# HGRN's level products as tiles of 32 keys by 32 queries, merged once a level

## The chip, the cores and the metric

One Trainium2 chip, of which one core is used. The metric is the device time of one launch in microseconds (us), the median of the runs shown. Engines are named as the profile names them: PE is TensorE (PEld its weight loads), DVE is VectorE, ACT is ScalarE, POOL is GpSimd, SP is SyncE.

## What is computed

One inference step of a layer with two mixers (an SSD scan and an HGRN2 scan) and a feed-forward part, for 128 context tokens and 1024 latent tokens, 1152 in all. The change is in HGRN2, eight heads of 128 keys and 128 values:

```python
attn = jnp.einsum("bcihk,bcijhk,bcjhk->bcijh", qc, decay, kc)
o_intra = jnp.einsum("bcijh,bcjhv->bcihv", attn, vc)
contrib = jnp.einsum("bcjhk,bcjhv->bchkv", kc * jnp.exp(b[:, :, -1:] - b), vc)
starts, s_fin = _carry_chunk_states(chunk_decay, contrib, s0.astype(f32))
o_off = jnp.einsum("bcihk,bchkv->bcihv", qc * jnp.exp(b), starts)
o = (o_intra + o_off).reshape(bt, length, n_heads, vd)
```

`attn` needs a decay between each key and each query, separately for each of the 128 key components. It is run forward and backward and the two are added. Inputs and outputs are float32.

## The kernel before

All 1152 tokens are nine chunks of 128, in three blocks of three chunks (`NB`, `CB`; a block is 384 columns, `BW`). After a setup, `mixers` runs a loop over eight groups (g = 0 to 7); then come the merge of the branches and the feed-forward part, which the change leaves alone. A group has a stage A (SSD) and a stage B (HGRN's level products and scan). Each stage is cut into slots, written out by hand. In a slot PE first makes one unit of the projection (`project`, line 726, 24 matmuls 128x384 on a weight split in two parts) and then that slot's small work, in stage B `hgrn(g, k)`. The unit of slot k goes to bank k % 2, which ACT and DVE empty: for the convolved tiles (slots 3 to 14 of stage B) ACT scales the bank into `acc` (line 1000), DVE adds four taps from the bank (line 1350) and so frees it, ACT takes tanh (line 987) and DVE multiplies (line 1331). PE needs the bank of slot k again at the start of slot k + 2. The last group has gate columns there and no convolution.

The decay between a key and a query of one chunk is made by levels. Level 0 is the diagonal. Level lv from 1 to 7 covers the pairs whose positions first differ in bit lv - 1, so that halves of size s = 2^(lv-1) face each other. A step is one level of one block: step i is level i // 3, block i % 3, 24 steps a group, two in each of slots 0 to 11. In a step:

- PE makes, for each of three chunks, one product of 128 keys by 128 queries (line 840 for level 0, line 843 for the others) into one of six banks;
- before that, from level 1 on, ACT has copied the keys of the level into `ka` or `kt_all`, so that the forward and the backward half stand interleaved (line 1129);
- after it, POOL multiplies keys and queries in place by the decays of the level (line 1765, two instructions a step);
- DVE merges the three products into the matrix `at`: at level 0 by a product with the identity (line 1490), later by a predicated copy under the mask of the level (line 1496). It does this one slot later.

The decays of the levels are pairwise products of the decays of single tokens. DVE joins them in slots 2 and 4 (`join_decays`, lines 1465 and 1471). In slots 12 and 13 PE turns the keys (line 856), in 13 and 14 it sums keys by values (line 866), and in slot 15 it makes the output from `at` and the chunk states (lines 875 to 880). An `EVENT_SEMAPHORE` or a wait on an instruction holds an engine's queue in order. A float32 matmul leaves two weight loads and two matmul records in the trace.

Of the kernel before, what the change touches and what calls it, by code (L numbers as in the profile page):

```python
# [12 lines left out]
P = 128  # L13
# [3 lines left out]
T = 1152  # L17
# [31 lines left out]
SCANS_AT = (1, 2, 3)  # L49

LEVELS = 7

NSTEP = (LEVELS + 1) * NB
TURNS = [("kf", 0), ("kb", 2), ("kf", 1), ("kb", 1), ("kf", 2), ("kb", 0)]
# [77 lines left out]


K_ID, K_ONE = 0, 128
K_EPS, K_EPS4, K_1, K_PICK, K_W = 256, 257, 258, 260, 262


def build(nc, cst_in, masks_in, x_prompt, x_sample, c_in, state_ssm, state_hgrn, c_ctx, norm_mix_w, norm_ffn_w,
          ada_w, ada_b, w_in, ssd_conv_w, ssd_conv_b, ssd_dt_bias, ssd_a_log, ssd_d, ssd_norm_w, hgrn_norm_w,
          w_ssd_out, w_hgrn_out, w_out, ffn_w1, ffn_w3, ffn_w2, norm_final_w,  # L140
          y_prompt, y_sample, new_ssm, new_hgrn):
    with ExitStack() as ctx:
        def sb(name, shape, dt=F32, stack=ctx):
            return stack.enter_context(nc.sbuf_tensor(name, shape, dt))

        def sem(name):
            return ctx.enter_context(nc.semaphore(name))
# [24 lines left out]
        w_landed = [sem("w_landed0"), sem("w_landed1")]  # L172
        m_w_in = [sem(f"m_w_in{i}") for i in range(2)]
        with ExitStack() as keep_h:
            masks = sb("masks", [P, LEVELS, P], U8, keep_h)
            h_hi = sb("h_hi", [P, KT, T], F32R, keep_h)
            h_lo = sb("h_lo", [P, KT, T], F32R, keep_h)
            with ExitStack() as scope:
                setup(nc, scope, sb, sem, locals())
            with ExitStack() as scope:  # L180
                mixers(nc, scope, sb, sem, locals())
        x_acc = sb("x_acc", [P, KT, T])
        with ExitStack() as scope:
            merge_and_ffn(nc, scope, sb, sem, locals())
        with ExitStack() as scope:
            last_norm(nc, scope, sb, sem, locals())


def setup(nc, scope, sb, sem, m):
# [13 lines left out]
    cth = sb("cth", [P, 16], F32, scope)  # L203
    aff = sb("aff", [P, KT, 2], F32, scope)
    junk = h_f32[:, :, :].rearrange("p a n -> p (a n)")[:, 0:D]
    masks_f = raw[1][:, 0:LEVELS, :].rearrange("p l i -> p (l i)")
    ACT_HI = (2, 5, 7)
    UNITS = NB * KT
    HBANKS = 6
# [233 lines left out]
def mixers(nc, scope, sb, sem, m):  # L443
# [6 lines left out]
    S = banks[2:8]  # L450
    LV_BANKS = (S[1], S[3], S[4], S[2], S[0], S[5])

    w_hi = [sb(f"w_hi{i}", [P, KT, P], F32R, scope) for i in range(2)]
    w_lo = [sb(f"w_lo{i}", [P, KT, P], F32R, scope) for i in range(2)]
    acc = [sb(f"acc{i}", [P, BW], F32, scope) for i in range(2)]
# [38 lines left out]
    with ExitStack() as hgrn_scope:  # L494
        kt_all = sb("kt_all", [P, 4 * BW], F32, hgrn_scope)
        ktok = [kt_all[:, i * BW:(i + 1) * BW] for i in range(4)]
        k_sum = kt_all[:, 0:T]
        d_two = kt_all[:, 0:T].rearrange("p (d n) -> p d n", d=2)
        ka = [sb("ka", [P, BW], F32, hgrn_scope), ktok[3]]
        hs_f = sb("hs_f", [P, NC - 1, P], F32, hgrn_scope)  # L500
        hs_b = sb("hs_b", [P, NC - 1, P], F32, hgrn_scope)
        at = [sb(f"at{i}", [P, BW], F32, hgrn_scope) for i in range(NB)]
    with ExitStack() as ada_scope:
        ada = [sb(f"ada_late{i}", [P, KT, ADA_T * P], F32, ada_scope) for i in range(2)]
        mod_row = [sb(f"mod_row_late{i}", [P, ADA_T * P], F32, ada_scope) for i in range(2)]
# [50 lines left out]
    ka_ready = Count(sem("ka_ready"), LEVELS * NB)  # L556
    kt_ready, kt_kept = Count(sem("kt_ready"), 6), Count(sem("kt_kept"), 6)
    kc_ready, kc_used = Count(sem("kc_ready"), 6), Count(sem("kc_used"), 6)
    lv_ready, lv_used = Count(sem("lv_ready"), NSTEP), Count(sem("lv_used"), NSTEP)
# [36 lines left out]
    with nc.Block() as block:  # L596
# [117 lines left out]
        def _(pe):  # L714
# [108 lines left out]
            def hgrn(g, k):  # L823
                for i in steps_in(k):
                    lv, b = level(i)
                    if lv == 0:
                        pe.wait_ge(q_ready, g * 3 + 1)
                    else:
                        pe.wait_ge(ka_ready.sem, ka_ready.at(g, i - NB + 1))
                    if i in (1, 4):  # L830
                        pe.wait_ge(ms_read, g * NB + (2 if i == 1 else 3))
                    elif i in (3, 5):
                        pe.wait_ge(v_kept, g * NB + (2 if i == 3 else 3))
                    elif i >= 6:
                        pe.wait_ge(lv_used.sem, lv_used.at(g, i - 5))
                    for j in range(CB):
                        c = b * CB + j
                        out = LV_BANKS[i % 6][:, chunk(j)]
                        if lv == 0:
                            last = pe.matmul(out, k_sum[:, chunk(c)], q_t[:, chunk(c)], start=True, stop=True)  # L840
                        else:
                            s = 1 << (lv - 1)
                            last = pe.matmul(out.rearrange("p (n two s) -> p n two s", two=2, s=s),  # L843
                                             ka[i % 2][:, chunk(j)], pairs(1, 2, s, c * P, P), start=True, stop=True)
                    last.then_inc(lv_ready.sem, 1)
                for i in turns_in(k):
                    kind, b = TURNS[i]
                    if i == 0:
                        pe.wait_ge(up_ready.sem, up_ready.at(g, LEVELS * NB))
                    if i < 3:  # L850
                        pe.wait_ge(lv_used.sem, lv_used.at(g, (20, 21, 24)[i]))
# [6 lines left out]
                for i in sums_in(k):  # L858
                    kind, b = TURNS[i]
                    pe.wait_ge(kt_kept.sem, kt_kept.at(g, i + 1))  # L860
                    if i == 0:
                        pe.wait_ge(lv_used.sem, lv_used.at(g, NSTEP))
# [106 lines left out]
        def _(act):  # L969
# [142 lines left out]
            def hgrn(g, k):  # L1112
# [5 lines left out]
                                      ).then_inc(hs_loaded, 16)  # L1118
                for i in steps_in(k):
                    lv, b = level(i)  # L1120
                    if lv == 0:
# [6 lines left out]
                    s = 1 << (lv - 1)  # L1128
                    act.activation(ka[i % 2][:, :].rearrange("p (n two s) -> p n two s", two=2, s=s),
                                   pairs(0, 3, s, b * BW, BW), ACT.Copy).then_inc(ka_ready.sem, 1)  # L1130
                for i in turns_in(k - 1):
                    wait(kt_ready, g, i + 1)
                    if i == 0:
# [167 lines left out]
        def _(dve):  # L1301
# [178 lines left out]
            def hgrn(g, k):  # L1480
                for i in steps_in(k - 1):
                    lv, b = level(i)
                    wait(lv_ready, g, i + 1)
                    if i == 0:
                        dve.wait_ge(y_final, g + 1)
                    out = at[b][:, :].rearrange("p (c i) -> p c i", i=P)
                    src = LV_BANKS[i % 6][:, 0:BW].rearrange("p (c i) -> p c i", i=P)
                    if lv == 0:
                        mask = ident.rearrange("p (a i) -> p a i", a=1)
                        ins = dve.tensor_tensor(out, src, mask.broadcast_to([P, CB, P]), ALU.mult)  # L1490
                    else:
                        wait(lv_used, g, i - NB + 1)

                        dve.sem_inc(merge_clear, 1)
                        mask = masks[:, lv - 1, :].rearrange("p (a i) -> p a i", a=1)
                        ins = dve.copy_predicated(out, mask.broadcast_to([P, CB, P]), src)
                    ins.then_inc(lv_used.sem, 1)
                join_decays(g, k)
                for i in sums_in(k - 1):
                    kind, b = TURNS[i]  # L1500
# [745 lines left out]
def constants(np):  # L2246
# [2 lines left out]
    i = np.arange(P)  # L2249
    cst[:, K_ID:K_ID + P] = np.eye(P)  # L2250
    cst[:, K_ONE:K_ONE + P] = 1
    apart = i[:, None] ^ i[None, :]
    masks = np.zeros((P, LEVELS, P), np.float32)
    for lv in range(LEVELS):
        masks[:, lv] = (apart >= 1 << lv) & (apart < 2 << lv)
    cst[:, K_PICK:K_PICK + 2] = i[:, None] % 32 == np.arange(2)[None, :]
    cst[:, K_EPS], cst[:, K_EPS4], cst[:, K_1] = EPS, 4 * EPS, 1
    return cst, masks

# [17 lines left out]
```

## Time and profile before

| | us |
|---|---|
| median of 3 runs | 3286.6 |
| lowest and highest | 3285.23 and 3287.52 |
| the profiled execution's own time | 3285.52 |
| its span, first to last instruction | 3283.7 |
| PE busy in the span | 3171.0 |
| DVE busy | 1596.6 |
| ACT busy | 1234.1 |
| POOL busy | 692.1 |

The span's 1.8 us less than the execution's time are launch and end. Busy time of PE is no measure of what its work costs: matmul records overlap, so a record's mean of 280 ns stands for 112 ns of the engine's time. What a matmul costs is read from the distance between the starts of two. Stage B of the first group begins near 311 us of the span and is used for all rows below.

### The profile page before, as it was taken

The page shows a single profiled execution, that of the slowest core. Times are in us where ns is not written, and L with a number is a line of the kernel's source. Part 1 is how long each engine was busy: PE and PEld are TensorE (multiplying, and loading weights), DVE is VectorE, ACT ScalarE, POOL GpSimd, SP SyncE. Part 2 cuts the span into 40 slices and gives each one's busy share as a digit, 9 for nine tenths or more (in the row PEclk, how much of TensorE's full clock was granted, in tenths as well). Part 3 has the DMA queues.
Part 4 walks back from the last instruction along what each step waited for, and adds up shares of the span by engine and source line. Part 5 has one row for each costly group of instructions (what it writes and reads, how often), then busy time and mean ns, then how long its engine had stood idle before and what let it go on. Part 6 is the DMA issues. An engine that isn't in the chain of part 4 may idle for free. (4 is left out here: it accounts for less than half of the span.)

```text
span 3283.7 us, 54125 instructions
## 1 busy us (share of the span) xinstructions
PE 3171.0 (97%) x19088; PEld 3081.6 (94%) x19088; DVE 1596.6 (49%) x2765; ACT 1234.1 (38%) x2323; POOL 692.1 (21%) x887
## 2 busy tenths in 40 slices
PE   5999999999999999999999998999979999999997
PEld 4799999999999999999999997999969999999996
DVE  3546746567467565674575524344242222322333
ACT  6345455454553554544535423212241201111113
POOL 0013434245234342452444410000200000000000
PEclk8999999999999999999999998999989999999998
DMA  7522122122131221222212225433311111111112
GB/s 260 195 84 97 52 73 72 45 73 73 48 106 39 73 73 44 74 73 62 91 38 74 79 71 162 141 115 90 87 39 39 44 39 45 45 39 45 40 38 76
DMA packets 287470, 250.58 MB, mean 76 GB/s; under 512 B 11304, under 2 KB 259088, under 8 KB 287248
## 3 DMA queue, kind: packets, MB, share of 16 engines
q1 hardware_dynamic: 250752, 197.43, 19.4%
q10 hardware_dynamic: 36496, 50.35, 5.0%
q8 instruction: 121, 1.98, 0.2%
q14 instruction: 101, 0.83, 0.1%
HBM read 211.26 MB, written 36.47 MB: 75 GB/s over the span
## 5 line engine op out<-in xcount | busy, mean ns | idle before, releaser
L726 PE MATMUL bank<-h_hi,w_hi 128*128 128x384 f32 (+1 forms) x2520 | 876.9, 348 | 16.3 <-DVE w_lo L1318 9.5
L726 PE MATMUL bank<-h_hi,w_lo 128*128 128x384 f32 (+1 forms) x2520 | 846.3, 336 | 0.0
L726 PE MATMUL bank<-h_lo,w_hi 128*128 128x384 f32 (+1 forms) x2520 | 845.5, 336 | 0.0
L1941 PE MATMUL bank<-a_hi,v_hi 128*128 128x384 f32 x1440 | 489.9, 340 | 34.0 <-DVE a_lo L2152 14.5
L726 PEld LDWEIGHTS bank<-h_hi,w_hi 128*128 128x128 f32 (+1 forms) x2520 | 473.3, 188 | 29.4 <-issue 16.0
L1941 PE MATMUL bank<-a_lo,v_hi 128*128 128x384 f32 x1440 | 485.0, 337 | 0.0
L1941 PE MATMUL bank<-a_hi,v_lo 128*128 128x384 f32 x1440 | 484.8, 337 | 0.0
L726 PEld LDWEIGHTS bank<-h_lo,w_hi 128*128 128x128 f32 (+1 forms) x2520 | 473.6, 188 | 3.6
L726 PEld LDWEIGHTS bank<-h_hi,w_lo 128*128 128x128 f32 (+1 forms) x2520 | 472.4, 187 | 1.3
L1765 POOL TENSOR_TENSOR kq<-kq,fg 128x384 f32<-128x384 f32 x288 | 282.8, 1012 | 274.5 <-PE bank L843 273.1
L1941 PEld LDWEIGHTS bank<-a_hi,v_hi 128*128 128x128 f32 x1440 | 272.7, 189 | 47.5 <-issue 33.7
L1941 PE MATMUL bank<-b_hi,v_hi 128*128 128x384 f32 x912 | 305.0, 334 | 0.2 <-DVE v_lo L2042 0.2
L1941 PE MATMUL bank<-b_hi,v_lo 128*128 128x384 f32 x912 | 305.0, 334 | 0.0
L1941 PE MATMUL bank<-b_lo,v_hi 128*128 128x384 f32 x912 | 305.0, 334 | 0.0
L1350 DVE SCALAR_TENSOR_TENSOR acc<-bank,taps,acc 128x372 f32<-128x372 f32 (+5 forms) x512 | 249.4, 508 | 101.9 <-ACT acc L1000 91.6
L1941 PEld LDWEIGHTS bank<-a_lo,v_hi 128*128 128x128 f32 x1440 | 273.3, 190 | 0.0
L1941 PEld LDWEIGHTS bank<-a_hi,v_lo 128*128 128x128 f32 x1440 | 272.8, 189 | 0.0
L1964 ACT ACTIVATE v_hi<-raw 128x1024 fp32r<-128x1024 f32 x99 | 104.7, 1058 | 282.6 <-PE bank L1941 276.5
L1088 ACT ACTIVATE cumb<-cumb,tok_g 128x128 f32<-128x128 f32 x576 | 176.6, 389 | 86.0 <-POOL cumb L1735 55.1
L2097 DVE TENSOR_TENSOR small<-small,bank 128x384 f32<-128x384 f32 x66 | 36.6, 554 | 296.3 <-PE bank L1941 296.3
L1941 PEld LDWEIGHTS bank<-b_hi,v_hi 128*128 128x128 f32 x912 | 171.2, 188 | 0.5 <-issue 0.5
L1941 PEld LDWEIGHTS bank<-b_lo,v_hi 128*128 128x128 f32 x912 | 171.2, 188 | 0.0
(258 smaller groups left out, 4369.9 us busy)
## 6 DMA issues: line engine op xcount, KB each, us to landing
raw<-in_w_in SPq DMA_DIRECT2D x104, 512.0 KB, 4.1
cumb<-cum_scratch SPq DMA_DIRECT2D x72, 512.0 KB, 5.7
raw<-in_ffn_w SPq DMA_DIRECT2D x60, 512.0 KB, 3.9
ada_late<-in_ada_w SPq DMA_DIRECT2D x8, 2048.0 KB, 9.0
small<-gate_scratch ACTq DMA_DIRECT2D x72, 192.0 KB, 2.4
gate_scratch<-th ACTq DMA_DIRECT2D x48, 192.0 KB, 1.9
y_scratch<-x_t SPq DMA_DIRECT2D x8, 1152.0 KB, 4.4
small<-y_scratch ACTq DMA_DIRECT2D x48, 192.0 KB, 2.5
```

Source lines behind the costliest of these rows:

```text
L726: last = pe.matmul(out, w[i][:, k, 0:cols_n], h[:, k, blk(hb)], start=(k == 0 and j == 0), stop=(k == KT - 1 and j == 2))
L1088: last = act.activation(e, e, ACT.Exp, bias=tok_g[:, 0, c, r:r + 1])
L1350: ins = dve.scalar_tensor_tensor(out, src, taps[:, ti, j:j + 1], out, ALU.mult, ALU.add)
L1765: ins = pool.tensor_tensor(v, v, w.broadcast_to([P, 2, n, s]), ALU.mult)
L1941: last = pe.matmul(banks[3 * s + b][:, 0:BW], wp[s][:, k, :], operand[ap][:, k, blk(b)], start=(k == 0 and j == 0), stop=(k == kt - 1 and ...
L1964: act.activation(w_hi[s][:, :, :], raw[s][:, :, :], ACT.Copy).then_inc(w_high, 1)
L2097: dve.tensor_tensor(tmp[b][:, :], gate[b][:, :], bank, ALU.mult).then_inc(freed, 1)
```

## The change

The products of levels 0 to 5 lie within 32 consecutive positions. They are now made as tiles of 32 keys by 32 queries, four for each chunk (`w = 32`), each written to its own 32 partitions of the bank. All nine chunks of a level fit into one bank of 9 x 32 columns, so there is one bank a level and one merge a level, under masks of 128x32, into a compact buffer `at_in` of 128x288. After level 5 DVE copies its four diagonal blocks into the whole matrix `at_all`. Level 6 is made in tiles of 32x32 and level 7 in tiles of 64x64, straight from the scaled keys and queries without ACT's interleaved copy; they need no mask, and ACT copies them into `at_all`. POOL's work is the same.

```diff
                     for j in range(CB):
                         c = b * CB + j
-                        out = LV_BANKS[i % 6][:, chunk(j)]
-                        if lv == 0:
-                            last = pe.matmul(out, k_sum[:, chunk(c)], q_t[:, chunk(c)], start=True, stop=True)
-                        else:
-                            s = 1 << (lv - 1)
-                            last = pe.matmul(out.rearrange("p (n two s) -> p n two s", two=2, s=s),
-                                             ka[i % 2][:, chunk(j)], pairs(1, 2, s, c * P, P), start=True, stop=True)
+                        s = 1 << (lv - 1) if lv else 0
+                        w = max(BS, s)
+                        for t in range(P // w):
+                            rows = slice(w * t, w * (t + 1))
+                            out = lv_out(lv, b)[rows, j * w:(j + 1) * w]
+                            own = slice(c * P + w * t, c * P + w * (t + 1))
+                            other = slice(c * P + w * (t ^ 1), c * P + w * ((t ^ 1) + 1))
+                            if lv == 0:
+                                last = pe.matmul(out, k_sum[:, own], q_t[:, own], start=True, stop=True)
+                            elif lv <= IN_BLOCK:
+                                last = pe.matmul(out.rearrange("p (n two s) -> p n two s", two=2, s=s),
+                                                 ka[i % 2][:, j * P + w * t:j * P + w * (t + 1)],
+                                                 pairs(1, 2, s, c * P + w * t, w), start=True, stop=True)
+                            else:
+                                last = pe.matmul(out, (kf_t, kb_t)[t % 2][:, own], (qf_t, qb_t)[t % 2][:, other],
+                                                 start=True, stop=True)
                     last.then_inc(lv_ready.sem, 1)
...
+                for i in steps_in(k - 1):
+                    lv, b = level(i)
+                    if lv <= IN_BLOCK or (lv, b) in ((6, 0), (6, 1), (7, 0)):
+                        continue
+                    wait(lv_ready, g, i + 1)
...
+                    for t in range(P // w):
+                        rows = slice(w * t, w * (t + 1))
+                        last = act.activation(at_chunks[rows, cs, w * (t ^ 1):w * ((t ^ 1) + 1)],
+                                              src[rows, :].rearrange("p (c i) -> p c i", i=w), ACT.Copy)
+                    last.then_inc(blocks_kept.sem, 1)
...
                 for i in steps_in(k - 1):
                     lv, b = level(i)
+                    if lv > IN_BLOCK or b < NB - 1:
+                        continue
                     wait(lv_ready, g, i + 1)
...
-                        ins = dve.copy_predicated(out, mask.broadcast_to([P, CB, P]), src)
-                    ins.then_inc(lv_used.sem, 1)
+                        ins = dve.copy_predicated(out, mask.broadcast_to([P, NC, BS]), src)
+                    ins.then_inc(lv_merged.sem, 1)
+                    if lv == IN_BLOCK:
+                        wait(lv_merged, g, lv + 1)
+                        for t in range(P // BS):
+                            rows = slice(BS * t, BS * (t + 1))
+                            dve.tensor_copy(at_chunks[rows, :, BS * t:BS * (t + 1)], out[rows])
```

The masks, loaded in the setup, shrink from 128x896 to 128x160 float32, the constants grow from 262 to 292 columns.

How the instructions stand on PE at the end of slot 1 of the last group (`L726` before and `L739` after are the projection, of which one row of 24 is shown on each side). Before:

```order
L726 MATMUL bank<-h_hi,w_lo 128x384
L840 MATMUL bank<-q_t,kt_all 128x128 x3
L843 MATMUL bank<-kq,kt_all 128x128 x3
L726 MATMUL bank<-h_hi,w_hi 128x384
L726 MATMUL bank<-h_lo,w_hi 128x384
```

And after:

```order
L739 MATMUL bank<-h_hi,w_lo 128x384
L862 MATMUL bank<-q_t,kt_all 32x32 x12
L864 MATMUL bank<-kq,kt_all 32x32 x12
L739 MATMUL bank<-h_hi,w_hi 128x384
L739 MATMUL bank<-h_lo,w_hi 128x384
```

Six products of 128x128 have become 24 of 32x32, at the same place between the same projections.

On DVE, slots 3 and 4 of the looped groups, from the last tap of slot 3's unit to the first tap of slot 4's (`L1350` before is `L1388` after; the joins of the decays stand between, `L1471` and `L1509`). Before:

```order
L1350 SCALAR_TENSOR_TENSOR acc<-bank,taps,acc 128x6x62
L1305 REGISTER_ALU
L1496 COPY_PREDICATED at<-masks,bank 128x384
L1305 REGISTER_ALU
L1496 COPY_PREDICATED at<-masks,bank 128x384
L1305 REGISTER_ALU
L1305 ISA
L1471 TENSOR_TENSOR fg<-kt_all 128x2x288
L104 REGISTER_ALU
L1471 TENSOR_TENSOR fg<-fg 128x2x144
L104 REGISTER_ALU
```

And after:

```order
L1388 SCALAR_TENSOR_TENSOR acc<-bank,taps,acc 128x6x62
L1343 ISA
L1509 TENSOR_TENSOR fg<-kt_all 128x2x288
L105 REGISTER_ALU
L1509 TENSOR_TENSOR fg<-fg 128x2x144
```

The two merges ahead of the joins are gone; the joins, the weight's low part and the taps behind them stand as before.

## Rows read from the trace of the kernel before

**Rows 1.** The page: busy time of the engines; PE's granted clock in 40 slices.
```profile
PE 3171.0 (97%) x19088; PEld 3081.6 (94%) x19088; DVE 1596.6 (49%) x2765; ACT 1234.1 (38%) x2323; POOL 692.1 (21%) x887
...
PEclk8999999999999999999999998999989999999998
```
**Rows 2.** Who waited for whom, PE: us in total, times, longest.
```profile
PE bank L726 <- DVE acc L1350: 6.8, 7, 1.0
```
**Rows 3.** Timeline of PE, end of slot 5: start, us, what, [idle before].
```profile
344.21 0.34 PE L726 MATMUL bank<-h_hi,w_lo 128*128 128x384 f32 x1
344.38 0.83 PE L843 MATMUL bank<-kq,ka 128*128 128x128 f32 x6
345.05 0.83 PE L843 MATMUL bank<-kq,kt_all 128*128 128x128 f32 x6
346.86 0.41 PE L726 MATMUL bank<-h_hi,w_hi 128*128 128x384 f32 x1 [0.97 <-DVE acc L1350]
```
**Rows 4.** Timeline of PE: level 1 in slot 2, levels 2 and 3 in slot 4.
```profile
327.00 1.15 PE L843 MATMUL bank<-kq,ka 128*128 128x128 f32 x6
327.99 1.16 PE L843 MATMUL bank<-kq,kt_all 128*128 128x128 f32 x6
...
338.80 0.89 PE L843 MATMUL bank<-kq,ka 128*128 128x128 f32 x6
339.52 0.72 PE L843 MATMUL bank<-kq,kt_all 128*128 128x128 f32 x5
```
**Rows 5.** Timeline, PE and PEld: line 898, outputs at partitions 0, 32, 64, 96.
```profile
98.00 0.34 PE L726 MATMUL bank<-h_hi,w_lo 128*128 128x384 f32 x1
98.27 0.11 PEld L898 LDWEIGHTS bank<-ada_late,cs 128*2 128x2 f32 x8 [0.25 <-issue]
98.27 1.90 PE L898 MATMUL bank<-ada_late,cs 128*2 128x512 f32 x16
98.70 0.10 PEld L898 LDWEIGHTS bank<-ada_late,cs 128*2 128x2 f32 x4 [0.33 <-issue]
...
100.10 0.44 PE L726 MATMUL bank<-h_hi,w_hi 128*128 128x384 f32 x1
...
100.38 0.34 PE L726 MATMUL bank<-h_lo,w_hi 128*128 128x384 f32 x1
```
**Rows 6.** Windows: us, busy (count) of PE, PEld, DVE, ACT, POOL, clock, DMA share, GB/s.
```profile
98.30:100.00 1.70, 1.70 (x17) 0.28 (x16) 0.00 (x0) 1.68 (x2) 0.00 (x0) 1.00 0.00 0
...
333.16:346.86 13.70, 12.73 (x86) 12.57 (x85) 12.34 (x19) 4.88 (x9) 10.49 (x10) 1.00 0.14 38
...
10.00:55.00 45.00, 32.42 (x214) 21.02 (x214) 12.84 (x31) 27.92 (x53) 0.00 (x0) 0.87 1.04 386
```
**Rows 7.** Timeline of PEld: loads of 128 columns for products of 2 columns.
```profile
141.84 1.03 PEld L907 LDWEIGHTS bank<-cst,mod_row_late 128*128 128x128 f32 x8
```
**Rows 8.** Timeline of DVE, slots 3 to 5, [idle before].
```profile
334.14 2.54 DVE L1350 SCALAR_TENSOR_TENSOR acc<-bank,taps,acc 128x372 f32<-128x372 f32 x4 [4.20 <-ACT acc L1000]
336.59 1.08 DVE L1496 COPY_PREDICATED at<-masks,bank 128x384 f32<-128x384 uint8 x2
337.56 1.37 DVE L1471 TENSOR_TENSOR fg<-kt_all 128x576 f32<-128x576 f32 x1
...
344.19 2.52 DVE L1350 SCALAR_TENSOR_TENSOR acc<-bank,taps,acc 128x372 f32<-128x372 f32 x4
```
**Rows 9.** ACT's copies of a bank, line 1137: count, ns min/median/max; POOL, slot 2.
```profile
L1137 ACT ACTIVATE kt_all<-bank x48: 472/490/498, 386.1 to 1915.3; 128x384 f32<-128x384 f32 x48
...
328.24 4.61 POOL L1765 TENSOR_TENSOR kq<-kq,fg 128x384 f32<-128x384 f32 x4 [1.61 <-PE bank L843]
```
**Rows 10.** The page: DMA issue of the masks, KB and us to landing.
```profile
raw<-chunk_masks SPq DMA_DIRECT2D x1, 448.0 KB, 12.8
```
**Rows 11.** Timeline of DVE: the same product behind a weight split and alone.
```profile
357.83 1.24 DVE L1331 SCALAR_TENSOR_TENSOR c_t<-th,acc 128x384 f32<-128x384 f32 x1
...
362.38 0.55 DVE L1331 SCALAR_TENSOR_TENSOR c_t<-th,acc 128x384 f32<-128x384 f32 x1
```

More of the change, by code:

```diff
@@ L51 @@
 LEVELS = 7
+BS, IN_BLOCK = 32, 5
 NSTEP = (LEVELS + 1) * NB
@@ L134 @@
 K_ID, K_ONE = 0, 128
-K_EPS, K_EPS4, K_1, K_PICK, K_W = 256, 257, 258, 260, 262
+K_EPS, K_EPS4, K_1, K_PICK, K_W = 256, 257, 258, 260, 292
 def build(nc, cst_in, masks_in, x_prompt, x_sample, c_in, state_ssm, state_hgrn, c_ctx, norm_mix_w, norm_ffn_w,
@@ L174, in build @@
         with ExitStack() as keep_h:
-            masks = sb("masks", [P, LEVELS, P], U8, keep_h)
+            masks = sb("masks", [P, IN_BLOCK, BS], U8, keep_h)
             h_hi = sb("h_hi", [P, KT, T], F32R, keep_h)
@@ L205, in setup @@
     junk = h_f32[:, :, :].rearrange("p a n -> p (a n)")[:, 0:D]
-    masks_f = raw[1][:, 0:LEVELS, :].rearrange("p l i -> p (l i)")
+    masks_f = raw[1][:, 0:2, :].rearrange("p l i -> p (l i)")[:, 0:IN_BLOCK * BS]
     ACT_HI = (2, 5, 7)
@@ L451, in mixers, with lv_out @@
     LV_BANKS = (S[1], S[3], S[4], S[2], S[0], S[5])
+    def lv_out(lv, b):
+        if lv <= IN_BLOCK:
+            return LV_BANKS[lv][:, b * CB * BS:(b + 1) * CB * BS]
+        if lv == IN_BLOCK + 1:
+            return S[1][:, b * CB * BS:(b + 1) * CB * BS]
+        return S[0][:, b * BW // 2:(b + 1) * BW // 2] if b < 2 else S[2][:, 0:BW // 2]
     w_hi = [sb(f"w_hi{i}", [P, KT, P], F32R, scope) for i in range(2)]
@@ L501, in mixers @@
         hs_b = sb("hs_b", [P, NC - 1, P], F32, hgrn_scope)
-        at = [sb(f"at{i}", [P, BW], F32, hgrn_scope) for i in range(NB)]
+        at_all = sb("at_all", [P, T], F32, hgrn_scope)
+        at = [at_all[:, blk(b)] for b in range(NB)]
+        at_in = sb("at_in", [P, NC * BS], F32, hgrn_scope)
+    at_chunks = at_all[:, :].rearrange("p (c i) -> p c i", i=P)
     with ExitStack() as ada_scope:
@@ L555, in mixers @@
     up_ready = Count(sem("up_ready"), LEVELS * NB)
-    ka_ready = Count(sem("ka_ready"), LEVELS * NB)
+    ka_ready = Count(sem("ka_ready"), IN_BLOCK * NB)
     kt_ready, kt_kept = Count(sem("kt_ready"), 6), Count(sem("kt_kept"), 6)
     kc_ready, kc_used = Count(sem("kc_ready"), 6), Count(sem("kc_used"), 6)
-    lv_ready, lv_used = Count(sem("lv_ready"), NSTEP), Count(sem("lv_used"), NSTEP)
+    lv_ready, lv_merged = Count(sem("lv_ready"), NSTEP), Count(sem("lv_merged"), IN_BLOCK + 1)
+    blocks_kept = Count(sem("blocks_kept"), 3)
     merge_clear = sem("merge_clear")
@@ L827, in hgrn @@
                         pe.wait_ge(q_ready, g * 3 + 1)
-                    else:
[L829 to L835, printed above, removed]
+                    elif lv <= IN_BLOCK:
+                        pe.wait_ge(ka_ready.sem, ka_ready.at(g, i - NB + 1))
+                    else:
+                        pe.wait_ge(up_ready.sem, up_ready.at(g, i - 2 * NB + 1))
@@ L836, in hgrn @@
+                    if b == 0:
+                        if lv == 1 or lv == 4:
+                            pe.wait_ge(ms_read, g * NB + (2 if lv == 1 else 3))
+                        elif lv == 3 or lv == 5:
+                            pe.wait_ge(v_kept, g * NB + (2 if lv == 3 else 3))
+                        elif lv > IN_BLOCK:
+                            pe.wait_ge(lv_merged.sem, lv_merged.at(g, 1 if lv == 6 else 5))
                     for j in range(CB):
                         c = b * CB + j
-                        out = LV_BANKS[i % 6][:, chunk(j)]
@@ new lines, in hgrn @@
+                        w = max(BS, s)
[6 more added lines that the diff above has]
+                                last = pe.matmul(out, k_sum[:, own], q_t[:, own], start=True, stop=True)
+                            elif lv <= IN_BLOCK:
+                                last = pe.matmul(out.rearrange("p (n two s) -> p n two s", two=2, s=s),
[4 more added lines that the diff above has]
+                                                 start=True, stop=True)
@@ L850, in hgrn @@
                     if i < 3:
-                        pe.wait_ge(lv_used.sem, lv_used.at(g, (20, 21, 24)[i]))
+                        pe.wait_ge(lv_merged.sem, lv_merged.at(g, (2, 3, 6)[i]))
                     else:
@@ L861, in hgrn @@
                     if i == 0:
-                        pe.wait_ge(lv_used.sem, lv_used.at(g, NSTEP))
+                        pe.wait_ge(blocks_kept.sem, blocks_kept.at(g, 3))
                     elif i > 2:
@@ L1120, in hgrn @@
                     lv, b = level(i)
-                    if lv == 0:
+                    if lv == 0 or lv > IN_BLOCK:
                         continue
@@ L1130, in hgrn @@
                                    pairs(0, 3, s, b * BW, BW), ACT.Copy).then_inc(ka_ready.sem, 1)
+                for i in steps_in(k - 1):
[3 more added lines that the diff above has]
+                    wait(lv_ready, g, i + 1)
+                    w = 1 << (lv - 1)
+                    cs = slice(0, NC) if lv == 6 else slice(0, 2 * CB) if b == 1 else slice(2 * CB, NC)
+                    src = S[1][:, 0:NC * BS] if lv == 6 else S[0][:, 0:BW] if b == 1 else S[2][:, 0:BW // 2]
+                    for t in range(P // w):
[3 more added lines that the diff above has]
+                    last.then_inc(blocks_kept.sem, 1)
                 for i in turns_in(k - 1):
@@ L1482, in hgrn @@
                     lv, b = level(i)
+                    if lv > IN_BLOCK or b < NB - 1:
+                        continue
                     wait(lv_ready, g, i + 1)
-                    if i == 0:
+                    out = at_in[:, :].rearrange("p (c i) -> p c i", i=BS)
+                    src = LV_BANKS[lv][:, 0:NC * BS].rearrange("p (c i) -> p c i", i=BS)
+                    if lv == 0:
                         dve.wait_ge(y_final, g + 1)
[L1486 to L1490, printed above, removed]
+                        mask = cst[:, K_PICK:K_PICK + BS].rearrange("p (a i) -> p a i", a=1)
+                        ins = dve.tensor_tensor(out, src, mask.broadcast_to([P, NC, BS]), ALU.mult)
                     else:
-                        wait(lv_used, g, i - NB + 1)
+                        wait(lv_merged, g, lv)
                         dve.sem_inc(merge_clear, 1)
                         mask = masks[:, lv - 1, :].rearrange("p (a i) -> p a i", a=1)
-                        ins = dve.copy_predicated(out, mask.broadcast_to([P, CB, P]), src)
-                    ins.then_inc(lv_used.sem, 1)
+                        ins = dve.copy_predicated(out, mask.broadcast_to([P, NC, BS]), src)
[5 more added lines that the diff above has]
+                            dve.tensor_copy(at_chunks[rows, :, BS * t:BS * (t + 1)], out[rows])
                 join_decays(g, k)
@@ L2251, in constants @@
     cst[:, K_ONE:K_ONE + P] = 1
-    apart = i[:, None] ^ i[None, :]
-    masks = np.zeros((P, LEVELS, P), np.float32)
-    for lv in range(LEVELS):
+    apart = (i[:, None] % BS) ^ np.arange(BS)[None, :]
+    masks = np.zeros((P, IN_BLOCK, BS), np.float32)
+    for lv in range(IN_BLOCK):
         masks[:, lv] = (apart >= 1 << lv) & (apart < 2 << lv)
-    cst[:, K_PICK:K_PICK + 2] = i[:, None] % 32 == np.arange(2)[None, :]
+    cst[:, K_PICK:K_PICK + BS] = apart == 0
     cst[:, K_EPS], cst[:, K_EPS4], cst[:, K_1] = EPS, 4 * EPS, 1
```

## The prediction

> **What bounds the kernel now.** Read the page's busy shares first: PE is busy for 3171.0 us of 3283.7, DVE for 1596.6, and the granted clock is at full speed in nearly every slice [rows 1]. So PE's own work sets the time, and DVE, ACT and POOL matter only where PE waits for them. The list of PE's waits says where that is in the groups: line 726 waits for DVE's taps (line 1350) seven times, 6.8 us in all [rows 2]. The timeline shows the place, the start of slot 6 in groups 0 to 6 [rows 3]. Everything else in stage B is hidden behind PE. The change touches PE's work in 12 of the 24 (later 18) slots of each stage B, so I cost PE by the distance of starts, then ask what has become late.
>
> **PE's level products, removed.** Before, a step is three products, six records. In slot 5 six records start over 345.05 - 344.38 = 0.67 us, 0.112 each [rows 3]. Level 1, whose queries are read one by one, takes 0.99 / 6 = 0.165, level 2 takes 0.72 / 6 = 0.120 [rows 4]. A group has 144 records: 108 x 0.112 + 18 x 0.165 + 18 x 0.120 = 17.2 us, eight groups 138 us. There is no gap to the projection on either side in [rows 3] apart from the stall.
>
> **PE's tiles, added.** A group now has 252 products of 32x32 (levels 0 to 6: 7 x 9 x 4) and 18 of 64x64, 540 records instead of 144. All hangs on whether four tiles run at once. The trace has such products: line 898 writes four outputs to partitions 0, 32, 64 and 96. Its 16 matmul records come in rounds of four, and a round follows the last after 98.70 - 98.27 = 0.43 us [rows 5], at full clock [rows 6]. [...] And the first eight loads lie within 0.11 us though one takes 0.08: starting a record costs some 0.007 us.
>
> What a round of four costs with 32 columns is not in the trace. [...] With 128 columns, loads and not streams set the pace: eight loads for products of only two columns take 1.03 us, 0.12 each [rows 7], no less than the 0.112 of full products. A quarter of 0.12 is 0.03; I take 0.032, and 0.045 as the upper bound, should a start cost more. Level 1, a quarter of 0.165, takes 0.041. The 64-column rounds, two tiles at once, take half of 0.112, say 0.058. A group then has 108 rounds x 0.032 + 18 x 0.041 + 18 x 0.058 = 5.2 us.
>
> Entering and leaving the tiles costs too. From the last full matmul at 98.00 to the second one behind the block at 100.38 are 2.38 us [rows 5]. Less two ordinary distances (2 x 0.173) and four rounds (4 x 0.427), 0.32 us is left, some before the first tile record (98.27 instead of 98.17), the rest behind the last. I take 0.30, as some may belong to line 898's long products. Twelve slots, and one change from 32 to 64 columns in slot 10, estimated at two thirds of that, 0.2: 3.8 us a group.
>
> Sum: 5.2 + 3.8 = 9.0 us instead of 17.2, so 8.2 x 8 = **66 us less on PE**. Bounds: rounds of 0.027 give 4 us more, rounds of 0.045 take 13 us; switches of 0.2 or 0.4 are worth 10 us either way.
>
> [...]
>
> **The stall at slot 6, which grows.** A slot shortens from 4.17 + 1.34 to 4.17 + 0.68 us. The bank of slot 4 is freed by a DVE chain that starts when unit 3 ends at 333.16: ACT's scaling, taps until 336.68, two merges, six joins, weight split, product, taps until 346.71. DVE is busy for 12.34 of these 13.70 us [rows 6, 8]. PE's own work in the stretch is two projections and three blocks, 8.34 + 1.44 + 1.39 + 1.34 = 12.5 us, hence its 1.2 us of stall (0.97 in the record) [rows 3]. After: the two merges go, 337.56 - 336.59 = 0.97 us [rows 8], so the chain is 12.7; PE's own work is 8.34 + 3 x 0.68 = 10.4. The stall becomes 2.3 us, 1.1 more in each of seven groups: **+8 us**. Nothing at all if the joins finish sooner, +16 if DVE is as slow as before in other ways.
>
> **DVE, ACT and POOL elsewhere.** DVE loses 18 of its 24 merges and gets four copies of 32x288 in slot 9, at most 0.5 us each, at least 0.3; slot 9 grows by about 0.9 us. Its taps for slot 9 then end about 4.2 us after unit 9, and PE wants the bank after 5.5: hidden, at a cost of 0.3 us a copy if not. ACT loses six copies a group and gets eight in slots 11 and 12; a bank of 384 columns takes 0.490 [rows 9], so 0.3 to 0.5 each, 1.7 us a slot, where ACT otherwise waits for PE and DVE. They stand ahead of ACT's tanh and next scaling; both wait for PE's next unit or DVE's taps for longer than that. PE's turns in slots 12 and 13 wait for them and for POOL. POOL's four instructions take up to 4.61 us a slot at level 1 [rows 9] against a slot of 4.9: close, but within. I put all this at 0.
>
> **The setup.** From 10 to 55 us the DMA engines are full, at 386 GB/s [rows 6]. The masks, 448 KB [rows 10], become 80 KB, the constants 15 KB more: 0.36 MB / 386 GB/s = **-1 us**.
>
> **Sum.** 3285.5 (the profiled execution; the median is 1.1 higher) - 66 + 8 - 1 = 3226.5; on the median's scale **3228 us**. With its own bounds, 3212 to 3245.
>
> **The rivals.**
> Pace of DVE: a product behind a weight split took 1.24 us where it takes 0.55 alone [rows 11], since POOL works beside it. In slots 6 to 8 DVE's work for a unit (taps 2.5 to 3.1, merge 0.5, product 0.6 to 1.2, split 1.2) comes within 0.7 us of the new slot of 4.85. If it falls short by 0.7 us in three slots of seven groups, +15: 3243. For it: DVE hardly rests there. Against: it loses up to 1 us of merges in each slot.
>
> [...]
>
> The slower side, loads one at a time: the tiles multiply together, but their weights pass one path. Each load of 32 columns is then 0.032 us for itself: 504 x 0.032 + 36 x 0.058 + 3.8 = 22.0 us a group, 38 us more in all; the stall goes (-8), the setup stays at -1: 3314. It decides from loads of 0.024 us on. The two-column loads of line 898 are too short to exclude it; for parallel loads speaks only that nothing of them shows between the rounds.
> [...]
>
> **How the numbers follow.** Forecast 0.68, DVE's pace 0.12, start floor 0.06, serial loads 0.14. The range 3212 to 3260 holds the first two cases, 0.80. About 0.2% is what a measurement can tell; the first three cases are faster by more than that, less a remainder where the floor's case lies nearer to 3280: faster 0.84, same 0.03, slower 0.13.
>
> **What the new profile would show.** Tile records in rounds of four, a block of 24 products over about 0.4 us, the projection's second matmul 0.3 us later than in order; line 1350 as releaser of line 726 with some 16 us in seven waits. [...]

## The result and the profile after

The changed kernel took **3242.9 us** (3240.9 to 3245.2) where the kernel before took 3286.6 in the same comparison: ratio 0.9867, 95% interval 0.9853 to 0.9882. It is 43.7 us faster. The prediction said 3228 in a range of 3212 to 3260. The profiled execution took 3241.18 us, of which the span below is a part.

Read in the same order as before, first the page (against [rows 1]): PE is at 96% of the span (97% before), its clock at full speed in nearly every slice, and DVE has lost 60 us.

```profile
span 3239.4 us, 59907 instructions
...
PE 3117.4 (96%) x22256; PEld 3001.2 (93%) x22256; DVE 1537.1 (47%) x2653; ACT 1232.0 (38%) x2339; POOL 696.7 (22%) x887
...
PEclk8999999999999999999999999999989999999998
```

Then the list of PE's waits (against [rows 2]; us in total, times, longest). The wait for the taps has grown from 6.8 to 17.2 us. It still comes seven times. The small waits of the groups stand in both lists at nearly the same size (2.1 and 2.0 us in front of the output in slot 15, 3.8 and 3.3 us in stage A), and none has come in slots 7 to 11.

```profile
PE bank L739 <- DVE acc L1388: 17.2, 7, 2.5
```

The timeline of PE in slot 9 of the first group (level 6, columns as in [rows 3]) shows what a slot's 24 products cost when nothing waits:

```profile
361.82 0.34 PE L739 MATMUL bank<-h_hi,w_lo 128*128 128x384 f32 x1
362.09 0.63 PE L868 MATMUL bank<-kq 128*32 128x32 f32 x48
362.65 0.44 PE L739 MATMUL bank<-h_hi,w_hi 128*128 128x384 f32 x1
362.93 0.34 PE L739 MATMUL bank<-h_lo,w_hi 128*128 128x384 f32 x1
```

From the last record of the projection to the second one behind the block are 362.93 - 361.82 = 1.11 us; less two ordinary distances of 0.173, **the block costs 0.76 us**. I had forecast 0.68. Before it was 1.34.

The same view at the end of slot 5 (against [rows 3]) shows the stall, and something that I had not thought of:

```profile
338.29 0.40 PE L864 MATMUL bank<-kq,ka 128*32 128x32 f32 x24
338.50 0.42 PE L864 MATMUL bank<-kq,kt_all 128*32 128x32 f32 x24
341.30 0.66 PE L739 MATMUL bank<-h_hi,w_hi 128*128 128x384 f32 x1 [2.38 <-DVE acc L1388]
341.76 0.52 PE L739 MATMUL bank<-h_lo,w_hi 128*128 128x384 f32 x1
342.08 0.52 PE L739 MATMUL bank<-h_hi,w_lo 128*128 128x384 f32 x1
...
344.84 0.33 PE L739 MATMUL bank<-h_hi,w_lo 128*128 128x384 f32 x1
345.01 0.33 PE L739 MATMUL bank<-h_hi,w_hi 128*128 128x384 f32 x1
```

PE rests for 2.38 us instead of 0.97. Behind that the projection's records start 0.32 us apart instead of 0.17, until 344.8. Windows on slot 6 of three groups (us, busy and count of PE, PEld, DVE, ACT, POOL, granted clock, DMA share, GB/s) name the reason:

```profile
341.30:344.70 3.40, 3.40 (x11) 3.40 (x12) 3.10 (x8) 1.80 (x4) 1.96 (x2) 0.50 0.00 0
555.00:558.00 3.00, 3.00 (x19) 3.00 (x18) 2.89 (x8) 1.35 (x3) 1.53 (x2) 1.00 0.00 0
...
1406.20:1409.60 3.40, 3.40 (x13) 3.40 (x12) 3.29 (x10) 1.02 (x3) 0.93 (x1) 0.50 0.00 0
```

The granted clock fell from 1.00 to 0.50 for 3.4 us. That happened in four of the seven groups with a stall (1, 4, 5 and 6 of them, counted from 1), not in the second, third and seventh. A fall costs 1.5 to 1.6 us: nine distances from 341.76 to 344.64 take 2.88 us instead of 9 x 0.173 = 1.56, and the first and the last one 0.2 more. Measured over the 40 records behind each stall, the four falls cost 6.2 us together. In the kernel before no group has one.

### The profile page after: what moved, and what is told of

Same layout as the page of the kernel before. It is cut to its first block and busy times, and to the rows that moved or that the text cites. A ratio compares the mean times of both kernels' runs of the same rounds, so it can differ in the third digit from the quotient of the medians.

```text
span 3239.4 us, 59907 instructions
## 1 busy us (share of the span) xinstructions
PE 3117.4 (96%) x22256; PEld 3001.2 (93%) x22256; DVE 1537.1 (47%) x2653; ACT 1232.0 (38%) x2339; POOL 696.7 (22%) x887
## 3 DMA queue, kind: packets, MB, share of 16 engines
q8 instruction: 145, 2.38, 0.3%
## 5 line engine op out<-in xcount | busy, mean ns | idle before, releaser
L739 PE MATMUL bank<-h_hi,w_hi 128*128 128x384 f32 (+1 forms) x2520 | 879.3, 349 | 26.6 <-DVE acc L1388 17.2
L739 PE MATMUL bank<-h_hi,w_lo 128*128 128x384 f32 (+1 forms) x2520 | 847.9, 336 | 0.0
L739 PE MATMUL bank<-h_lo,w_hi 128*128 128x384 f32 (+1 forms) x2520 | 846.7, 336 | 0.0
L739 PEld LDWEIGHTS bank<-h_hi,w_hi 128*128 128x128 f32 (+1 forms) x2520 | 474.8, 188 | 43.9 <-issue 25.9
L739 PEld LDWEIGHTS bank<-h_lo,w_hi 128*128 128x128 f32 (+1 forms) x2520 | 475.3, 189 | 3.6
L739 PEld LDWEIGHTS bank<-h_hi,w_lo 128*128 128x128 f32 (+1 forms) x2520 | 474.1, 188 | 1.3
L1388 DVE SCALAR_TENSOR_TENSOR acc<-bank,taps,acc 128x372 f32<-128x372 f32 (+5 forms) x512 | 249.4, 508 | 104.9 <-ACT acc L1025 94.6
```

What stands on the lines that cost most here:

```text
L739: last = pe.matmul(out, w[i][:, k, 0:cols_n], h[:, k, blk(hb)], start=(k == 0 and j == 0), stop=(k == KT - 1 and j == 2))
L1388: ins = dve.scalar_tensor_tensor(out, src, taps[:, ti, j:j + 1], out, ALU.mult, ALU.add)
```

## The experiments

All times below are medians, and each ratio is against the kernel before, measured beside it on the same chip. Beside after_again, fill_stall, early_join and before_early_join it took 3287.2; beside same_tile_next, tiles_twice, copies_twice and masks_old_size 3286.3; beside fill_half, one_tile and two_of_three 3284.4. These last three and masks_old_size are single runs, so their times are known to a few us only, and the argument rests on their traces. The changed kernel's names and lines are used.

**after_again: the changed kernel beside the next three.** No edit.

> The changed kernel once more, to compare the next runs with: 3243 us. A stall of about 2.4 us in front of slot 6 in seven groups, about 17 us in the list of PE's waits; if the granted clock's fall behind it is a matter of chance, another number of groups than four shows it.

Measured: 3241.5 us (3237.1 to 3244.1), ratio 0.9862 (0.9847 to 0.9877). The stall again, 17.4 us in seven; the clock fell in groups 1, 2, 3 and 4. The number is four again, but the groups are others. So the stall is fixed, and in which groups the clock falls is not.

**fill_stall: PE kept at work in the stall.**

```
+                if k == 5 and not isinstance(g, int):
+                    pe.wait_ge(lv_merged.sem, lv_merged.at(g, 1))
+                    for _ in range(10):
+                        pe.matmul(S[1][:, 0:P], ident, ident, start=True, stop=True)
```

> PE multiplies the identity by itself ten times (about 2.2 us, result unused) where it stalls in front of slot 6 in groups 0 to 6. Theory (the granted clock falls because PE rests there, and that costs 1.6 us in about four groups, apart from the idle time): no group shows a granted clock of 0.5 in slot 6, and the time is about 6 us below the changed kernel, 3237. Rival (the clock falls by itself or for another reason, DVE's chain sets when slot 6 may start and nothing else is lost): dips stay, 3243 or a little more.

Measured: 3235.7 us (3232.4 to 3237.8), ratio 0.9848 (0.9834 to 0.9861), 5.7 below after_again. Timeline of PE, the same place; then the window on slot 6:

```profile
338.98 2.50 PE L874 MATMUL bank<-cst 128*128 128x128 f32 x20
341.59 0.41 PE L739 MATMUL bank<-h_hi,w_hi 128*128 128x384 f32 x1
341.84 0.33 PE L739 MATMUL bank<-h_lo,w_hi 128*128 128x384 f32 x1
```
```profile
341.60:345.00 3.40, 3.40 (x20) 3.40 (x21) 3.11 (x8) 1.79 (x4) 1.98 (x2) 1.00 0.00 0
```

No group has a fall. Useless work of 2.5 us makes the kernel faster, because slot 6 starts as early as in after_again (341.6 and 341.7) and runs at full clock. The two intervals overlap, so the difference of times alone would be weak; the records' distance (0.17 instead of 0.32 us) and the clock carry it. It holds beyond the profiled execution too: the mean granted clock is 0.985 or 0.986 in all five runs here, and 0.982 to 0.985 in the eight of the changed kernel.

**fill_half: half of that work, so that a rest of about 1 us stays.** The same edit with `range(5)`.

> As fill_stall, but with five products of the identity instead of ten, so that PE still rests for about 1.3 us in front of slot 6. Theory (the clock fell because the rest grew from 1.0 us to 2.3 or more): no granted clock of 0.5 in slot 6 of any group, and the time of fill_stall, 3236. Rival (any rest at this place can bring the clock down): dips in some groups, 3237 to 3243.

Measured in a single run: 3233.1 us. PE's waits, and slot 6's window:

```profile
PE bank L739 <- DVE acc L1392: 8.1, 7, 1.2
```
```profile
341.80:345.20 3.40, 3.40 (x20) 3.40 (x21) 3.12 (x8) 1.80 (x4) 1.98 (x2) 1.00 0.00 0
```

Rests of 1.04 to 1.23 us, no fall in any group. So a rest at this place isn't enough: behind seven of this length the clock stayed at 1.00.

**early_join: the cause of the stall moved away.** DVE joins the decays one slot earlier, ahead of slot 3's taps; they can't stay in `fg`, which POOL still reads there, and lie in `hs_f` and `hs_b`.

```
-    for n in (4, 8, 16, 32, 64):
-        decays.append(fg[:, :, off:off + T // n])
+    spare = [v.rearrange("p c t -> p (c t)") for v in (hs_f[:, 1:NC - 1, :], hs_b[:, 0:NC - 2, :])]
+    for n in (4, 8, 16, 32, 64):
+        if n == 16:
+            off = 0
+        room = spare[n >= 16][:, off:off + 2 * (T // n)]
+        decays.append(room.rearrange("p (d n) -> p d n", d=2))
...
-                if k == 4:
-                    wait(up_ready, g, NB)
+                if k == 3:
                     wait(decay_ok, g, 1)
```

> DVE joins the decays of levels 3 to 7 in slot 3, in front of that slot's taps, where it waits for ACT for 4.2 us, instead of in slot 4; the joined decays lie in a free buffer. Same result. Theory (the stall in front of slot 6 comes from the joins in DVE's chain, and the fall of the clock from the stall): line 739 no longer waits for line 1388 in slot 6, no dip of the clock, 17 + 6 us less than the changed kernel: 3219. Rival 1 (slots 3 and 4 are both at DVE's pace, the stall moves to slot 5 or is halved): 3230 to 3236. Rival 2 (POOL is slowed by the joins beside its level 1, and PE waits for it in slot 4): 3243 or above.

Measured: **3219.2 us** (3217.8 to 3221.8), ratio 0.9798 (0.9785 to 0.9812): 22.3 us below after_again, and the fastest kernel of this study. Line 739 (here 743) no longer waits for the taps in any slot of the groups, and no clock falls there. DVE's timeline, slots 3 and 4, against [rows 8]:

```profile
325.11 0.49 DVE L1538 COPY_PREDICATED at_in<-masks,bank 128x288 f32<-128x288 uint8 x1
325.49 0.82 DVE L1512 TENSOR_TENSOR hs_f<-kt_all 128x576 f32<-128x576 f32 x1
...
331.02 0.93 DVE L1512 TENSOR_TENSOR hdec<-hs_b 128x18 f32<-128x18 f32 x1
331.88 2.53 DVE L1392 SCALAR_TENSOR_TENSOR acc<-bank,taps,acc 128x372 f32<-128x372 f32 x4
334.32 1.22 DVE L1360 TENSOR_TENSOR w_lo<-raw,w_hi 128x1024 fp32r<-128x1024 f32 x1
```

The joins take 6.5 us here, beside POOL's level 1, and end as the taps may begin. It is a narrow fit: the taps end at 331.88 + 2.53 = 334.41, and PE takes that bank at 334.49:

```profile
334.16 0.40 PE L868 MATMUL bank<-kq,kt_all 128*32 128x32 f32 x24
334.49 0.45 PE L743 MATMUL bank<-h_hi,w_hi 128*128 128x384 f32 x1
```

**before_early_join: the same edit in the kernel before.**

> The same move of the joins in the kernel before, whose level products are still 128x128. Theory: only the 6.8 us of stall go, and there was no fall of the clock to go: 3280 us. With the run early_join it gives the tiles' own gain without the stall: 3280 - 3219 = 61 us. Rival (the joins' place also costs elsewhere): 3286 or above.

Measured: 3277.8 us (3275.3 to 3279.9), ratio 0.9973 (0.9962 to 0.9983), 9.4 below the kernel before beside it. The stall is gone. It was worth more than the 6.8 us of its records: the block in front of it costs 1.58 us besides the rest of 0.97, where it costs 1.34 without a stall, so each stall was 1.2 us, 8.5 in seven.

```profile
346.16 0.34 PE L730 MATMUL bank<-h_hi,w_lo 128*128 128x384 f32 x1
346.34 0.83 PE L847 MATMUL bank<-kq,ka 128*128 128x128 f32 x6
347.00 0.83 PE L847 MATMUL bank<-kq,kt_all 128*128 128x128 f32 x6
347.59 0.42 PE L730 MATMUL bank<-h_hi,w_hi 128*128 128x384 f32 x1
347.85 0.33 PE L730 MATMUL bank<-h_lo,w_hi 128*128 128x384 f32 x1
```

A block of six products costs 347.85 - 346.16 - 2 x 0.173 = 1.34 us. With early_join this gives the change's gain without any stall, whatever the setup is worth included: 3277.8 - 3219.2 = **58.6 us**. Summed over the 96 blocks of the two traces in the same way, the blocks (with the few other products that stand in slots 0 and 1 of both) cost 140.5 us and 83.1 us: 57.4 us less. From the first record of the projection to its last, which leaves out the setup and the end, the two traces differ by 58.9 us. The three agree to 1.5 us.

**one_tile: all tiles on the same columns of PE.**

```
-                            out = lv_out(lv, b)[rows, j * w:(j + 1) * w]
+                            out = lv_out(lv, b)[slice(0, BS) if lv <= IN_BLOCK else rows, j * w:(j + 1) * w]
```

> All products of levels 0 to 5 are written to the first 32 partitions, so all use the same 32 columns of PE; the values of these levels are therefore wrong, their number and size are not. Theory (tiles run beside each other only on different columns; alone, a record of 32 columns takes 0.030 us, as the steps of 0.026 to 0.032 in the run same_tile_next say): a block of 48 records costs 48 x 0.03 + 0.3 = 1.75 us instead of 0.76. Rival (neighbours in one tile overlap too, and same_tile_next shows the pace of everything): 1.14 us, as in same_tile_next.

Measured in a single run: 3299.7 us, 15 above the kernel before.

```profile
339.47 0.34 PE L739 MATMUL bank<-h_hi,w_lo 128*128 128x384 f32 x1
339.74 0.94 PE L864 MATMUL bank<-kq,ka 128*32 128x32 f32 x24
340.52 0.92 PE L864 MATMUL bank<-kq,kt_all 128*32 128x32 f32 x24
341.38 0.44 PE L739 MATMUL bank<-h_hi,w_hi 128*128 128x384 f32 x1
341.66 0.34 PE L739 MATMUL bank<-h_lo,w_hi 128*128 128x384 f32 x1
```

The block costs 341.66 - 339.47 - 0.35 = 1.84 us, or 0.032 for each record (0.78 us over 24 of them). That is what I took for a round of four. So four tiles on four sets of columns do cost one record's time, loads included (0.032 us a round in the changed kernel, 0.032 a record here), and small products alone would have been no gain: 540 records instead of 144 lose.

**same_tile_next: the same products in an order that visits one tile three times in a row.** The loop over `t` stands outside, that over `j` inside.

> Same products and same result, but in each step the three chunks of one tile come one behind the other, and then the next tile, so that neighbouring products use the same columns of PE. Theory (the gain is that four tiles load and multiply at the same time): a record then costs about 0.03 us instead of 0.008 (a quarter of the 0.12 us of a load of 128 columns), a block of 24 products about 48 x 0.03 + 0.3 = 1.7 instead of 0.76 to 0.80; about 80 blocks x 0.95 = 76 us more, less the stall at slot 6, which is filled (17 + 6): 3296, slower than the kernel before. Rival (PE looks far enough ahead to run tiles together in any order): 3243. Rival (small products are cheap by themselves): 3243 to 3260.

Measured: 3264.6 us (3263.6 to 3271.4), ratio 0.9940 (0.9923 to 0.9957). My 3296 was wrong, and so were the rivals' 3243 and 3243 to 3260. PE's timeline (from the last record of the projection to the second one behind the block, some rows left out):

```profile
335.26 0.34 PE L739 MATMUL bank<-h_hi,w_lo 128*128 128x384 f32 x1
335.53 0.56 PE L864 MATMUL bank<-kq,ka 128*32 128x32 f32 x21
335.89 0.22 PE L864 MATMUL bank<-kq,kt_all 128*32 128x32 f32 x1
...
335.98 0.20 PE L864 MATMUL bank<-kq,ka 128*32 128x32 f32 x1
335.98 0.56 PE L864 MATMUL bank<-kq,kt_all 128*32 128x32 f32 x21
336.47 0.44 PE L739 MATMUL bank<-h_hi,w_hi 128*128 128x384 f32 x1
336.75 0.34 PE L739 MATMUL bank<-h_lo,w_hi 128*128 128x384 f32 x1
```

Products of the second step (`kt_all`) start at 335.89, while the last of the first (`ka`) starts at 335.98, though it stands before them in the program: these records, on different tiles, did not even start in program order. The block costs 1.14 us (336.75 - 335.26 - 0.35), a little over a third of the way from 0.76 to 1.84: the next tile starts while the last one's products are still being started, so part of the concurrency is left. Order matters less than I thought, and still matters by 0.38 us a block.

**tiles_twice: each product of levels 0 to 5 issued twice.** `for t in list(range(P // w)) * 2` there.

> Each product of levels 0 to 5 is issued twice into the same place; same result. Nine slots a group have 96 records instead of 48. Theory A (rounds of four at 0.032 us, as in the first three quarters of each block): 12 rounds x 0.032 = 0.38 us a slot more, 27 us in all, of which about 8 vanish in the stall: 3262. Theory B (the end of each block, where records come 0.0165 us apart instead of 0.008, shows that PE is out of prefetched instructions there; everything beyond some 36 records goes at that pace): 48 x 0.0165 = 0.79 us a slot, 57 us in all, of which 17 and the clock's 6 vanish: 3277, near the kernel before.

Measured: 3260.0 us (3258.5 to 3263.5), ratio 0.9923 (0.9906 to 0.9939), with a stall of only 8.0 us and no falls of the clock. That is theory A's 3262. PE's timeline of one of the shortest blocks, some rows left out:

```profile
1862.59 0.34 PE L739 MATMUL bank<-h_hi,w_lo 128*128 128x384 f32 x1
1862.85 0.60 PE L864 MATMUL bank<-kq,ka 128*32 128x32 f32 x46
...
1863.30 0.61 PE L864 MATMUL bank<-kq,kt_all 128*32 128x32 f32 x46
1863.84 0.44 PE L739 MATMUL bank<-h_hi,w_hi 128*128 128x384 f32 x1
1864.12 0.34 PE L739 MATMUL bank<-h_lo,w_hi 128*128 128x384 f32 x1
```

It costs 1864.12 - 1862.59 - 0.35 = 1.19 us instead of 0.76: 0.42 us for 12 more rounds, 0.035 each. In the trace the first 36 records come at 0.008 us each, some twelve more slowly, and then the fast pace comes again.

**two_of_three: blocks of 32 records.** `if lv <= IN_BLOCK and j == 1: continue`.

> The middle one of the three chunks of each step of levels 0 to 5 is left out; a slot has 16 products, 32 records. Theory (after some 36 records PE has used up what it had prefetched, and the pace halves): no slow end; block 0.763 - 12 x 0.0165 - 0.032 = 0.53 us. Rival (each block ends slowly, however long it is): 0.763 - 4 x 0.032 = 0.64 us, with the last 12 records 0.0165 apart.

Measured in a single run: 3237.2 us. The shortest blocks cost 0.59 us, eight even rounds of 0.032 and no slow end, as the theory has it; but neither 0.53 nor 0.64 is 0.59, since the 12 slow records take 0.012 us each on average, and not 0.0165. A slow end appears only in blocks longer than some 36 records (none in 32, one in 48) and costs 0.04 us. No run shows its cause; that PE had used up prefetched instructions, as I supposed here and in tiles_twice, was not shown either.

The run tells more by its stall. With less work PE rests longer, 2.8 us:

```profile
PE bank L739 <- DVE acc L1390: 19.7, 7, 2.8
```

and now the clock falls in six of seven groups. It fell once more in this trace, at 198 us of the span, ahead of the first group, for 6.8 us, and there PE had not rested at all:

```profile
198.30:205.10 6.80, 6.80 (x22) 6.04 (x22) 0.00 (x0) 2.40 (x6) 1.77 (x11) 0.53 0.75 251
```

In front of it stands, without a gap, a row of small products (line 934 on 2 columns, line 945 on 64x64, lines 948 and 949), as in every other run, and in none of the twelve others does the clock fall there. That fall costs 3.1 us: from the first record of line 948 to the 60th behind it are 13.56 us, elsewhere 10.42. The nine lighter slots a group should bring some 12 us (the blocks' sum is 71.9 instead of 83.8). The longer stall (2.5), two more falls in front of slot 6 (3) and this one (3) take most of it back, hence 3237 instead of 3243.

**copies_twice: DVE's copies of the diagonal blocks and ACT's of levels 6 and 7 done twice**, the second time into `hs_f` and `hs_b`, which are free there.

> Every copy of a diagonal block (DVE, slot 9, 4 x 0.44 us) and of a block of levels 6 and 7 (ACT, slots 11 and 12, 8 x 0.32 to 0.49 us) is done a second time into a buffer that is not used. Theory (they are hidden behind PE): no change, 3243, no new waits of PE in slots 9 to 13. Rival (DVE's or ACT's pace is near PE's there): up to 8 x (1.8 + 3.2) = 40 us more, 3283.

Measured: 3245.1 us (3243.6 to 3246.6), ratio 0.9875 (0.9859 to 0.9892): 2 to 4 us more, in place of 40. PE's waits show six new ones, of about 0.2 us each:

```profile
PE bank L739 <- DVE acc L1393: 18.9, 13, 2.5
```
```profile
368.95 0.44 PE L739 MATMUL bank<-h_hi,w_hi 128*128 128x384 f32 x1 [0.17 <-DVE acc L1393]
```

They stand two slots behind DVE's copies. The copies (0.44 us each, four of them) are hidden once and not quite twice: by 4 x 0.44 - 0.17, DVE had some 1.6 us to spare, an estimate.

**masks_old_size: the masks' transfer at its old 448 KB.**

> The masks' transfer in the setup carries 448 KB again (zeros behind the 80 KB that are used); all else as changed. If the 2 us by which the setup became shorter are those bytes, the first projection starts 1 to 2 us later than the changed kernel's 77.5 us of the span; if they come from elsewhere, it starts at 77.5.

Measured in a single run: 3239.4 us; the first projection starts at 79.3 us of the span. The kernel before has 79.4 and before_early_join 80.2, the changed kernel 77.5 twice. But other kernels with the small masks had 77.7, 77.7, 77.8, 77.8, 77.9, 78.7 and 79.1 as well, and one, two_of_three, 79.3. The start varies by nearly the 1.8 us in question, so the bytes as its cause stay **open**.

## Why the prediction was right, and where it was off

**The direction and the mechanism held.** Four tiles on four sets of columns load and multiply in 0.032 us, one record's time on a single set: one_tile gives back all of the gain and 15 us beyond, as the rival of serial loads would have (a block of 1.84 us; I had priced that rival at 22.0 / 12 = 1.83). The start floor, a least distance between the starts of two records, to which I gave 0.06, showed in no run: the records of a round start 0.007 us apart in all blocks. DVE's pace in slots 6 to 8 did not count either: PE's list has no wait there. Its slow products were real: in the kernel before line 1331 takes 0.54 to 0.56 us in the 68 cases where POOL rests and 0.86 to 1.27 in the 28 where POOL works beside it. The measured 3242.9 is that rival's 3243 all the same, which is chance; its sign would have been waits in slots 7 to 11, and there are none.

| term | forecast | measured | from |
|---|---|---|---|
| level products on PE | -66 | -57.4 | early_join against before_early_join |
| stall in front of slot 6 | +8 | +9 | 17.5 against 8.5 us; in the records of the waits 17.2 against 6.8 |
| the clock behind the stall | none | +6 | 4 falls, 6.2 us; fill_stall -5.7 |
| setup | -1 | about -2, cause open | start of the first projection |
| sum | -59 | -44 | measured difference 43.7 |

That the sum closes so well is in part chance. In the two profiles the stretch from the first to the last record of the projection is 44.2 us shorter, where the first three terms give 42, and the stretch behind it is 1.8 us longer, about what the setup is shorter. No run looks into either.

**The term that was mis-sized** is "tiles added": 9.0 us a group. It came out at 17.2 - 57.4 / 8 = 10.0. A clean block is 0.76 where the sum has 0.384 + 0.30 = 0.68: 0.04 is the slow end, 0.04 more is spent on the two changes between tiles and full products, for which I had taken 0.30 from line 898 (the row itself gave 0.32). In ten such blocks that is 0.8 us a group; pauses between the two steps of a slot make up the other 0.2. Rounds of 0.032 were right, and level 1's of 0.041 (its block costs 0.84 for 12 rounds). No run shows the lower bound of 0.027 for a round, on which the forecast's "4 us more" stands, nor 0.427 for one of line 898: the runs have 0.032, and [rows 5] has 0.43. Those of 64 columns come out at (1.05 - 0.34) / 12 = 0.059, for which the sum has 0.058.

**The stall** was right in place, count and nearly in size: 2.3 us each became 2.5, and "some 16 us in seven waits" were 17.2. early_join shows that the joins in slot 4 made it. Two slips in the text around it changed nothing: stage B has 18 slots and not 24, and the rival of serial loads takes the stall at 8 us where [rows 2] has 6.8; counted as here, 8 was nearer.

**The term that was missing** is the clock. I asked who is late when PE gets faster, and not what a longer rest does to PE itself. Rests of 0.96 to 1.71 us (the kernel before, fill_half, tiles_twice, same_tile_next) brought no fall in 28 cases; rests of 2.3 to 2.5 brought a fall in four of seven cases in each of the profiles of after, after_again and copies_twice, and in two of seven in masks_old_size; rests of 2.8 in six of seven. In which groups it comes changes from run to run. Each of the 20 falls took the granted clock from 1.00 to 0.50, for 3.4 us. The fall ahead of the first group in two_of_three came without any rest, so a rest is not the only thing that brings one; no run here shows what does. The falls alone do not explain why the changed kernel's times scatter by 4 to 7 us: fill_stall, whose clock is even, scatters by 5.4, and same_tile_next, with no fall in its profile, by 7.8.

**The covers held.** Copies on ACT and DVE cost nothing; copies_twice gives the slack behind them, some 1.6 us on DVE.

So of the 59 us forecast, 15 did not come: 9 as dearer tiles, 1 in the stall, 6 in the clock, with 1 the other way. All three misses lie on the same side, and the time stayed inside the sum's own bounds, 3212 to 3245, by 2 us, though those bounds hold nothing for the clock. early_join takes back the last two and the old stall as well: 22 us, for a change that alone was worth 9.

## What to carry to other kernels

Small products on separate column tiles of PE paid in full here where neighbours in program order lay on different tiles (0.76 us a block, against 1.14 with each tile visited three times in a row): 0.008 us a record against 0.032 on one tile, plus 0.34 us a block for entering and leaving the tiles together, so make few and long blocks. When an engine that sets the time becomes faster, look first for the place where another engine's chain already holds it, since the gain turns into rest there; and rests of 2.3 us and more cost clock on top here, in 20 of 35 cases. Price both by moving the other engine's work, and, where that can't be done, fill the rest with work that is thrown away.

## What the runs showed of the hardware that I had not expected

- Useless products in a rest made a kernel faster: 2.5 us of them a group, 5.7 us less in all.
- The granted clock can fall where PE has no rest: in two_of_three to 0.50 for 6.8 us (0.53 over the window shown) behind a row of small products, in one trace of thirteen.
- Loads of 32 columns run beside each other on different tiles: in slot 9 of the changed kernel 48 loads of 0.11 us each lie within 0.52 us, and eight records with their loads take 0.064 us, where one_tile takes 0.25.
- Products on the next tile start beside those still running on the last one, and before some that stand ahead of them in the program: same_tile_next, with each tile visited three times in a row, costs 1.14 us a block, and one_tile 1.84.
- From about a block's 37th record on the pace drops from 0.008 to 0.012 us a record for some 12 records, and recovers in the longer blocks of tiles_twice.
